# Two of four token-tile loads moved from SyncE's DMA queue to ScalarE's, in a diffusion backbone layer on 8 cores

**Trace summary.** One profiled execution on the slowest core, in us unless ns is written; L12 is line 12 of the kernel. 1 busy time (PEld: TensorE's weight loads), 2 busy tenths in 40 slices (PEclk: granted clock), 3 DMA queues, 4 the chain that ended last, 5 costly groups with the idle time before them and its releaser, 6 DMA issues.

```text
span 949.4 us, 18242 instructions; the slowest of 8 cores (937.5 to 949.4 us)
## 1 busy us (share of the span) xinstructions
PE 876.3 (92%) x6495; PEld 444.7 (47%) x6495; DVE 332.0 (35%) x563; ACT 458.8 (48%) x697; POOL 185.7 (20%) x206
## 2 busy tenths in 40 slices
PE   1668888899999999999999999999999999999997
PEld 1333343565555555555544444444444444444443
DVE  0226767773324455555444222211112112221112
ACT  3047765799989999999544211111111111111111
POOL 3053312000000232323234100012331000000322
PEclk9969999799989999999999999999999999999999
DMA  8994906355622262212635899667322553410232
GB/s 177 186 231 126 207 21 103 80 117 133 101 44 90 47 156 90 90 64 91 116 111 93 163 144 144 101 95 138 122 99 79 89 77 56 74 17 1 89 133 89
DMA packets 55063, 99.37 MB, mean 105 GB/s; under 512 B 3376, under 2 KB 32560, under 8 KB 54848
## 3 DMA queue, kind: packets, MB, share of 16 engines
q0 software_dynamic: 37792, 46.47, 32.8%
q1 hardware_dynamic: 17184, 51.73, 16.1%
HBM read 125.58 MB, written 16.78 MB: 150 GB/s over the span
## 4 chain that ended last, share of the span: by engine, by line
PE 85%; DMA 4%; DVE 4%; issue 3%; ACT 2%; POOL 1%; DVEq 0%; another core or an unknown queue 0%; SPq 0%; POOLq 0%; ACTq 0%
PE ps L880 16%; PE ps L867 16%; PE ps L862 16%; PE ps L671 12%; PE ps L695 7%; PE ps L562 6%; PE ps L761 4%; DMA win<-w_in 3%; PE ps L832 2%; PE ps L730 1%; DMA QT<-Rq 1%; PE ps L847 1%; PE ps L754 1%; ACT junk L902 1%; PE ps L629 1%
## 5 line engine op out<-in xcount | busy, mean ns | idle before, releaser
L994 ACT ACTIVATE PT<-ps 128x1024 bf16<-128x1024 f32 x230 | 228.3, 1032 | 15.2 <-PE ps L671 11.5
L671 PE MATMUL ps<-QT,KT 96*128 96x512 bf16 x512 | 165.8, 388 | 2.1 <-ACT PT L994 1.6
L862 PE MATMUL ps<-h2T,wst 128*128 128x512 bf16 x704 | 166.3, 379 | 1.4 <-ACT sg L1011 1.3
L867 PE MATMUL ps<-h2T,wst 128*128 128x512 bf16 x704 | 166.3, 379 | 0.6 <-DVE act L1346 0.6
L1011 ACT ACTIVATE sg<-ps 128x512 f32<-128x512 f32 x88 | 52.5, 597 | 219.9 <-PE ps L862 219.9
L880 PE MATMUL ps<-wd,act 128*128 128x512 bf16 x704 | 152.3, 379 | 2.3 <-DVE act L1346 2.3
L1346 DVE TENSOR_TENSOR act<-sg,ps 128x512 bf16<-128x512 f32 x88 | 60.4, 686 | 216.3 <-PE ps L867 213.5
L695 PEld LDWEIGHTS ps<-Vt,PT 128*128 128x128 bf16 x1840 | 86.6, 99 | 64.7 <-issue 20.6
L880 PEld LDWEIGHTS ps<-wd,act 128*128 128x128 bf16 x704 | 68.8, 98 | 85.8 <-issue 3.2
L867 PEld LDWEIGHTS ps<-h2T,wst 128*128 128x128 bf16 x704 | 68.8, 98 | 83.9 <-issue 1.1
L862 PEld LDWEIGHTS ps<-h2T,wst 128*128 128x128 bf16 x704 | 68.4, 98 | 83.0 <-issue 2.3
(11 more groups left out here) (183 smaller groups left out, 806.5 us busy)
## 6 DMA issues: line engine op xcount, KB each, us to landing
wst<-w_gate POOLq DMA_DIRECT2D x10, 1024.0 KB, 11.0
wst<-w_up POOLq DMA_DIRECT2D x10, 1024.0 KB, 15.2
xst<-x SPq DMA_DIRECT2D x16, 512.0 KB, 10.0
wring<-w_ada POOLq DMA_DIRECT2D x4, 2048.0 KB, 19.3
p7x<-x SPq DMA_DIRECT2D x16, 512.0 KB, 4.1
x1s<-p7x SPq DMA_DIRECT2D x16, 512.0 KB, 2.9
p7x<-x1s SPq DMA_DIRECT2D x16, 512.0 KB, 3.9
out<-p7x SPq DMA_DIRECT2D x15, 512.0 KB, 2.9
```

The source lines that it names most:

```text
L671: s = e.matmul(pb(n % 5), lhsT=k_of(h, n % 18), rhs=QTl[tq][0:96, h, :], start=True, stop=True)
L862: m = e.matmul(pb(6), lhsT=wst[k % 2][0][:, kc, fi * 128:(fi + 1) * 128], rhs=h2T[:, kc, tok:tok + 512], start=kc == 0, stop=kc == 7)
L867: m = e.matmul(pb(7), lhsT=wst[k % 2][1][:, kc, fi * 128:(fi + 1) * 128], rhs=h2T[:, kc, tok:tok + 512], start=kc == 0, stop=kc == 7)
L994: e.activation(out=pt_of(m)[:], in_=psum[:, n0 % 5:n0 % 5 + k, :].rearrange("p a b -> p (a b)"), func=AF.Exp).then_inc(a_exp, 1)
```

**Starting point.**

| what | value |
|---|---|
| time, median of 3 (lowest to highest) | 946.51 us (946.07 to 951.25) |
| profiled execution, its own time | 950.96 us |
| its span, slowest core (core 3) | 949.4 us; the cores lie from 937.5 to 949.4 us |
| TensorE busy | 876.3 us, 92% of the span |
| ScalarE, VectorE, GpSimd busy | 458.8, 332.0, 185.7 us |
| granted TensorE clock, mean by core | 0.977 (core 3) to 0.990 (core 1) |
| DMA, q0 software_dynamic | 46.47 MB, 32.8% |
| DMA, q1 hardware_dynamic | 51.73 MB, 16.1% |
| loads of x into xst | 16 of 512 KB, median 10.0 us to landing |

**Task.**

```python
mod = jax.nn.silu(c) @ w_ada[l] + b_ada[l]
sh_m, sc_m, gt_m, sh_f, sc_f, gt_f = jnp.split(mod[:, None, :], 6, axis=-1)
h_lat = modulate(rms_norm(x, g_pre_mix[l]), sh_m, sc_m)   # h * (1 + scale) + shift
p_lat = h_lat @ w_in[l]
u_f, q_a, kv_a, kr_raw = jnp.split(p_lat, [512, 768, 896], axis=-1)
...
attn_l = mla_attention(qn_l, qr_l, k_nope, k_rope, v_all)
four_l = fourier_mix(u_f, w_fourier[l])
y_lat = jnp.concatenate([four_l, attn_l], axis=-1) @ w_out[l]
x = x + gt_m * rms_norm(y_lat, g_post_mix[l])
h2 = modulate(rms_norm(x, g_pre_ffn[l]), sh_f, sc_f)
x = x + gt_f * rms_norm(swiglu(h2, w_gate[l], w_up[l], w_down[l]), g_post_ffn[l])
```

**Patch.** ScalarE gets an action at the event A of the list (behind its copies of the transposes of tiles 0 to 3): it waits for the first half of w_in, as SyncE does, and issues the loads of tiles 5 and 7 on its own queue. SyncE issues tiles 4 and 6 there, and then the rotary tables as before. Buffers, semaphores, sizes and all other work stay. The two added loads also wait for event R of the buffer's first user.

```diff
@@ -900,6 +900,12 @@
                 if i:
                     e.wait_ge(a_xsq, i)
                 e.activation(out=junk[:], in_=xst[i % 5][:], func=AF.Square, accum_out=ssq8[:, i % 8:i % 8 + 1]).then_inc(a_xsq, 1)
+            elif kind == "A":
+                e.wait_ge(l_win, 16)
+                for i in (5, 7):
+                    e.wait_ge(p_t, i - 4)
+                    e.wait_ge(a_xrs, i // 5)
+                    e.dma_start(out=xst[i % 5][:], in_=x_d[i * 128:(i + 1) * 128, :]).then_inc(l_x[i % 5], 16)
             elif kind == "R":
                 k = ev[1]
                 c0 = 2 * k % 8
@@ -1543,7 +1549,7 @@
         e.dma_start(out=gqc[:], in_=gqc_d).then_inc(l_small, 16)
         e.dma_start(out=gkvc[:], in_=gkvc_d).then_inc(l_small, 16)
         e.wait_ge(l_win, 16)
-        for i in range(4, 8):
+        for i in (4, 6):
             load_x(i)
         load_rope(0)
         e.wait_ge(l_sh, 16)
```

**Effect.** About level: a run takes 0.38% more time than it did.

With tiles 5 and 7 on ScalarE's queue the kernel took 951.37 us, the median of 20 runs, and the kernel before, in 20 runs beside them, 947.20 us. The ratio is 1.0038, 95% interval 1.0027 to 1.0048, so the change costs 3.6 us (0.0038 x 947.2; by the interval 2.6 to 4.5 us), where 1.0 us had been forecast.

What follows compares the result with a forecast made beforehand. The prediction took the front of the kernel to be bound by transfers, not by an engine. Its sum was 946.5 + 1.3, less about 0.3 for earlier tiles, giving 947.5 us, range 943.8 to 951.0.

Steps and rivals of the forecast that it cites:

- The turns: DMA engines while tiles move: a second hardware queue gets turns, so GpSimd's queue's share falls from a half to a third.
- The landing: Second half of w_in on GpSimd's queue: put off by 2.5 us, through 214 more hardware packets at 0.0118 us each.
- The absorption: Before the shift products, which wait for wsh until 61.51 us: 1.1 us of the front's 2.4 us slide is absorbed.
- The return: On cores where a tile's landing comes last, its earlier arrival gives back about 0.3 us.
- wsh: The load the shift products wait for: should land as before, since the same bytes precede it.
- The way to a faster time: Queues share by transfer size, total flow rises, tile 7 and wsh land 2 us earlier: 944.5 us; over 0.5% faster 0.08.

**Why the prediction had the side right and the size too small.**

The prediction said: a second hardware queue cuts the turns of GpSimd's queue, the Fourier half of w_in lands 2.5 us later, 1.1 us of that is absorbed by the wait for wsh, 0.3 comes back through earlier tiles, and the kernel goes from 946.5 to 947.5 us. The measured ratio was 1.0038 (1.0027 to 1.0048), that is 3.6 us (2.6 to 4.5) and not 1.0.

**The main cause.** The Fourier half of w_in comes 3.0 us later, because it shares the DMA engines with two hardware queues and not with one. With nothing else changed than that VectorE scaled these columns 2.5 us later, all loads on SyncE's queue, the kernel before lost as much: ratio 1.0038 (1.0025 to 1.0051). With all four tiles on ScalarE's queue, so one hardware queue at a time, the ratio was 0.9985 (0.9974 to 0.9996), and with tiles 5 and 7 asked for on ScalarE's queue only after the half had landed, 1.0004 (0.9988 to 1.0020). So neither ScalarE as the issuer nor two queues as such cost the time, but two queues ahead of that landing.

**The turns (right).** The trace of the changed kernel shows 198, 199 and 198 packets on the three queues in the stretch where all were busy, and that of the kernel before 202 and 193 on two. The Trainium skill, page "DMA: Bandwidth & Descriptors", section "Queues, rings and completion order", says that each DMA engine goes round the queues that have work for it, one packet at a time. The trace agrees in that the counts are equal wherever all queues are busy. GpSimd's queue had the engines to itself at first: the tiles were asked for at 33.4 and 33.7 us on the two cores, and the first packets of a hardware queue fall between 37 and 38 us on both.

**The landing (right, a little small).** 2.5 us had been worked out; 12.9 - 9.9 = 3.0 us on the mean of the cores were measured, between the first scaling of the one half and that of the other. Between those two scalings the hardware queues moved 493 packets on the mean of the cores, against 262 before, so 231 more where 214 had been taken. At the prediction's 0.0118 us each that makes 2.7 us; the other 0.3 us is not accounted for.

**The clock (a term that was left out).** The prediction let the Fourier products start later and run as fast. But TensorE now stood idle for 3.92 us on core 2, its granted clock was 0.50, that is 1.2 GHz, in the first 4 us of the products, and the 32 products took 9.58 us where at full clock they took 7.39. On seven cores of the eight the clock fell, to between 0.50 and 0.63 in those 4 us, and on one in the kernel before. On the mean of the cores it took 3.9 us and not 3.2 from the first scaling of the Fourier columns to the first UT copy, and 4.5 and not 4.0 from there to the square of tile 4. Together that is 1.2 us, and with 14 idle matmuls put into the gap 1.2 us of the slide were gone, which confirms the term. The clock by itself cost more: from the scaling to the square of tile 4 it took 6.8 us on the one core that kept it and 8.3 on the mean, so 1.6 us; the kernel before lost 0.4 us in the same place, on three cores where the products of the other half were not yet done and on the one whose clock fell. The Trainium skill, page "TensorE: Matmul & The Clock Gate", section "HAM oscillation — how this bites in real kernels", tells of waits for a transfer behind which the next products start at the lower clock; this trace agrees, with a granted clock of 0.50 over 4 us behind a wait of 3.92 us.

**The absorption (wrong).** 1.1 us was to vanish in the wait for wsh. That slack was read on one core, the slowest of one execution, and which core is slowest changes from execution to execution. In the kernel before, the shift products waited for wsh on two cores of eight (by 1.1 us on core 3 and 0.4 on core 7), and on the other six for the copy of tile 7. From the square of tile 7 to the shift products the mean went from 6.9 to 6.7 us: 0.2 us was absorbed.

**The return (wrong).** 0.3 us was to come back through tiles that land earlier. Only one core of the kernel before had waited for a tile (0.92 us, core 7), so on the mean there was 0.1 us to return; in the changed kernel none waited.

**wsh (right).** It landed as before, at 59.9 us on the mean by the load that SyncE issues behind it: the bytes ahead of it are the same, only their order changed.

**The way to a faster time (did not happen).** It had the queues share by transfer size and the total flow rise, so that tile 7 and wsh both land 2 us earlier. The turns went by packets, as above. The total flow was a little higher, 264 GB/s against 251 while the queues shared the engines, but wsh landed when it had before, and the half of w_in ahead of it later.

The sum, on the mean of the cores: 3.0 for the landing, 1.2 for the clock, 0.2 more between the squares of tiles 4 and 7, less 0.2 absorbed, and 0.1 for a later first half, is 4.3 us (60.6 to 64.9 us for the start of the shift products), and the kernel pays 3.6 us. As to the 0.2 us more, ScalarE shows a wait of about 0.4 us ahead of the logarithm for tiles 4 and 5, on all eight cores, which no core of the kernel before had; it is there too in the two other kernels in which both queues load tiles, and not in the run with all of them on ScalarE's. What it waits for stays open. Whether 0.7 us of the 4.3 is taken up behind the front is not shown: 4.3 us lies inside the measured 2.6 to 4.5, and the slide is that of one execution.

**What to carry to other kernels.**

In this kernel asking for the same bytes from one more queue was not neutral: each busy queue got a turn, so one more of them took turns from the transfer that something was waiting for. Before loads are split over queues, look up which landing the chain of waits goes through in that stretch, and on which queue it is. If TensorE's first wait grows by microseconds, price the slower clock behind it as well, and read the slack on all cores and not on the slowest.

**What the runs showed of the hardware beyond that.**

With all four tiles and the rotary table on ScalarE's queue the kernel was as fast as before or a little faster (0.9985, 0.9974 to 0.9996); nothing in the trace of the front explains the 0.15%.

The queues' turns were equal in packets and not in bytes: with equal counts, the queue whose packets held 1.8 KB moved 0.36 MB in 7 us while each of the others moved 0.74 to 0.75 MB.

Whether a gap costs the clock is not told by its length alone. A gap of 2.08 us (core 4 of the kernel before) was followed by a granted clock of 0.57 over the next 4 us, and gaps of 2.70 and 2.83 us by 0.58 and 0.59 (cores 1 and 0 of the kernel whose columns were held back), while behind gaps of 3.01 and 3.22 us (cores 4 and 6 of that kernel) it stayed at 1.00.
